# Five V jobs of an attention head placed between its score units, with a lighter weight for a unit

**Profiler page.** How to read it: one execution, slowest core, us unless ns; L and a number is a source line. 1 busy time by engine, 2 the same in 40 slices (tenths; PEclk the granted TensorE clock), 3 DMA queues, 4 the chain that set the end, 5 groups by cost and what they waited for, 6 DMA issues and landing times.

```text
span 1944.1 us, 44887 instructions; the slowest of 8 cores (1935.2 to 1944.1 us)
## 1 busy us (share of the span) xinstructions
PE 1780.4 (92%) x15053; PEld 1132.3 (58%) x15232; DVE 1095.1 (56%) x2476; ACT 1035.6 (53%) x2012; POOL 442.8 (23%) x662
## 2 busy tenths in 40 slices
PE   4668998998999989989989998999998999999999
PEld 3446767767767777677677674444444444444444
DVE  3557868868778678587687693111155333333111
ACT  5777878778778778687777783111143111111000
POOL 4332312323223223132223222332231111110000
PEclk9789999999999999999999998999999999999999
DMA  9212303212113023032122225332196774430333
GB/s 249 98 55 58 68 5 69 55 21 73 34 37 89 2 55 71 2 70 56 20 64 44 34 65 85 44 43 24 21 245 167 93 85 51 44 33 12 109 111 106
DMA packets 138685, 129.66 MB, mean 67 GB/s; under 512 B 70528, under 2 KB 111584, under 8 KB 138464
## 3 DMA queue, kind: packets, MB, share of 16 engines
q0 software_dynamic: 79472, 42.48, 17.1%
q1 hardware_dynamic: 58992, 84.30, 14.6%
HBM read 152.19 MB, written 17.02 MB: 87 GB/s over the span
## 4 chain that ended last, share of the span: by engine, by line
PE 66%; DVE 13%; issue 9%; ACT 5%; DMA 4%; POOL 2%; DVEq 1%; SPq 0%; ACTq 0%; POOLq 0%
PE ps L1431 8%; PE ps L1412 8%; PE ps L1407 8%; PE ps L466 5%; PE ps L491 5%; PE ps L604 4%; PE ps L658 3%; PE ps L1234 3%; PE ps L1230 3%; PE ps L1243 3%; PE ps L1238 3%; DVE arena L892 3%; PE ps L544 2%; PE ps L472 2%; DMA hT<-x_seq 2%
## 5 line engine op out<-in xcount | busy, mean ns | idle before, releaser
L734 ACT ACTIVATE arena<-ps 128x512 bf16<-128x512 f32 (+1 forms) x560 | 307.5, 590 | 53.4 <-PE ps L519 41.8
L544 PE MATMUL ps<-arena 128*128 128x129 bf16 x2240 | 218.5, 221 | 15.4 <-DVE arena L892 12.7
L544 PEld LDWEIGHTS ps<-arena 128*128 128x128 bf16 x2240 | 166.6, 98 | 42.8 <-issue 28.4
L1441 ACT ACTIVATE arena<-ps 128x512 f32<-128x512 f32 x88 | 52.4, 597 | 247.5 <-PE ps L1407 247.5
L515 PE MATMUL ps<-arena 128*128 128x256 bf16 x576 | 155.9, 272 | 25.4 <-ACT arena L734 9.6
L1102 POOL TENSOR_SCALAR arena<-arena 128x128 bf16<-128x128 f32 x256 | 108.7, 443 | 293.0 <-DVE arena L989 250.0
L892 DVE TENSOR_TENSOR arena<-arena 128x1024 bf16<-128x1024 bf16 x216 | 165.2, 766 | 18.0 <-DMA arena<-mask_d 10.8
L1407 PE MATMUL ps<-hT,arena 128*128 128x512 bf16 x692 | 166.6, 381 | 4.0 <-DVE ohgT L1452 3.3
L1412 PE MATMUL ps<-hT,arena 128*128 128x512 bf16 x688 | 164.8, 379 | 0.8
L1107 POOL TENSOR_TENSOR arena<-arena 128x512 f32<-128x512 f32 x64 | 96.2, 1503 | 240.5 <-DVE arena L1008 240.5
L1448 DVE SCALAR_TENSOR_TENSOR arena<-arena,ps 128x512 f32<-128x512 f32 x88 | 60.5, 688 | 153.6 <-ACT arena L1441 153.6
(11 more groups left out here) (187 smaller groups left out, 3485.9 us busy)
## 6 DMA issues: line engine op xcount, KB each, us to landing
arena<-mask_d SPq DMA_DIRECT2D x216, 128.0 KB, 3.1
arena<-w_in POOLq DMA_DIRECT2D x72, 256.0 KB, 5.7
attT<-x_seq SPq DMA_DIRECT2D x16, 512.0 KB, 5.0
ohgT<-x_seq SPq DMA_DIRECT2D x16, 512.0 KB, 5.4
hT<-x_seq SPq DMA_DIRECT2D x16, 512.0 KB, 10.4
out<-hT SPq DMA_DIRECT2D x16, 512.0 KB, 9.3
hT<-out SPq DMA_DIRECT2D x32, 256.0 KB, 3.1
out<-hT SPq DMA_DIRECT2D x32, 256.0 KB, 2.4
```

The costliest lines, as they stand in the source:

```text
L544: mm = pe.matmul(O[:, qi * 130:qi * 130 + 129], P[:, c:c + 128], Vaug[:, 2 * n + r_, 0:129], start=(n == 0 and r_ == 0 and qi == 0), stop= ...
L734: act.activation(out=PT[u % 6][:, 0:w], in_=PS[RB[("u", u)]][:, 0:w], func=AF.Exp).then_inc(S["a_exp"], 1)
```

**Old kernel.**

| what | value |
|---|---|
| median of 3 runs | 1946.35 us |
| profiled execution, its own time | 1945.61 us |
| its span, slowest core (core 0) | 1944.1 us |
| spans of the eight cores | 1935.2 to 1944.1 us |
| granted TensorE clock, mean of core 0 | 0.981 |
| TensorE busy | 1780.4 us (92%) |
| VectorE busy | 1095.1 us (56%) |
| ScalarE busy | 1035.6 us (53%) |
| GpSimd busy | 442.8 us (23%) |

**Computes.**

```python
h = rmsnorm(x, attn_norm_g)
hq, hf, hi, hg, aq, ak, av, gl = split(h @ w_in)
y_hg = hgrn2_mix(hq, hf, hi, hg, lb, hg_out_norm_g) @ w_branch_hg      # 8 heads, recurrence over 4096 tokens
qh, kh, vh = rmsnorm(aq, q_norm_g), rmsnorm(ak, k_norm_g), av          # per head, 128 wide
# MoBA: each query sees its own block of 256 keys (causal) and the 3 best of the earlier blocks by q . mean(k)
p = softmax([q.k own block + bias, q.k chosen blocks + bias])
att = p_own @ v_own + p_past @ v_past
merged = sigmoid(gl0) * y_hg + sigmoid(gl1) * (att @ w_branch_attn)
x = x + merged @ w_out
x = x + (silu(h2 @ w_gate) * (h2 @ w_up)) @ w_down                     # h2 = rmsnorm(x)
```

**Modification.** The head's list of jobs is put in a new order: the first 15 (8 k, 4 q, v 0 to 2) come ahead of the units, and v 3 to 7 are put behind units 8, 22, 36, 48 and 62. The p.v matmuls wait for the V groups that they read, not for all eight. In head 0 the normalisation is interleaved with these first jobs: before with jobs 0 to 15 (six of them v), now with the first 11 (one v). The weight of a unit in `item_table` goes from 0.7 to 0.5. V jobs among the units use the banks 0, 1, 2 alone. The next head's V weights are loaded at unit 64 in place of unit 2. The scaling of the recurrence's state on GpSimd moves from slot 23 to 25 of its schedule.

```diff
--- before.py
+++ after.py
@@ -27,7 +27,7 @@
 NORM_STEPS = 4
 PVLAG = 5
 NCHUNK = 6
-C_U = 0.7
+C_U = 0.5
 T_Z = 0
 T_EU = 3
 T_L1 = 5
@@ -51,7 +51,7 @@
 T_AT = 25
 T_SN = 23
 T_UP = 25
-T_CA = 23
+T_CA = 25
 T_O = 28
 T_SQ = 29
 T_NS = 31
@@ -292,8 +292,10 @@
 
 
     UNITS = [(s_, n) for s_ in range(8) for n in range(2 * s_ + 2)]
-    JOBS = [("k", 0), ("v", 0), ("k", 1), ("v", 1), ("q", 0), ("k", 2), ("v", 2), ("k", 3), ("q", 1), ("v", 3),
-            ("k", 4), ("v", 4), ("k", 5), ("q", 2), ("v", 5), ("k", 6), ("k", 7), ("q", 3), ("v", 6), ("v", 7)]
+    JOBS = [("k", 0), ("v", 0), ("k", 1), ("q", 0), ("k", 2), ("k", 3), ("q", 1), ("k", 4), ("k", 5), ("q", 2),
+            ("k", 6), ("k", 7), ("q", 3), ("v", 1), ("v", 2), ("v", 3), ("v", 4), ("v", 5), ("v", 6), ("v", 7)]
+    NPRE = 15
+    V_AFTER = {8: 15, 22: 16, 36: 17, 48: 18, 62: 19}
     JOB_COST = {"k": 1.95, "q": 1.95, "v": 1.8, "u": C_U, "n": C_N}
     KQ_BEFORE = [sum(1 for kind, _ in JOBS[:x] if kind != "v") for x in range(20)]
     LAG = 3
@@ -308,14 +310,16 @@
     tiles = 4 + LAG
     ITEMS += [(0, "n", t_) for t_ in range(tiles)]
     for h_ in range(H):
-        for x_, (kind, i_) in enumerate(JOBS):
+        for x_, (kind, i_) in enumerate(JOBS[:NPRE]):
             ITEMS.append((h_, kind, x_))
-            if h_ == 0 and x_ + 1 < 20 and JOBS[x_ + 1][0] == "k":
+            if h_ == 0 and x_ + 1 < NPRE and JOBS[x_ + 1][0] == "k":
                 while tiles < 4 * JOBS[x_ + 1][1] + 4 + LAG:
                     ITEMS.append((0, "n", tiles))
                     tiles += 1
         for u_ in range(72):
             ITEMS.append((h_, "u", u_))
+            if u_ in V_AFTER:
+                ITEMS.append((h_, "v", V_AFTER[u_]))
     NORM_END = ITEMS.index((0, "n", 31 + LAG)) + 1
 
     IS_KQ = [(i_[0], i_[2]) if i_[1] in ("k", "q") else None for i_ in ITEMS]
@@ -393,7 +397,7 @@
                 users.append(("mt", 2 * h_ + MASK_TR[x_]))
         else:
             users.append((kind, 20 * h_ + x_))
-            if x_ >= 3:
+            if 3 <= x_ < NPRE:
                 FOUR.add(users[-1])
             if x_ == 2 and h_ > 0:
                 users.append(("tr", 8 * h_ - 1))
@@ -527,8 +531,10 @@
             if n == 0 and s_ >= 2:
                 pe.wait_ge(S["a_tm"], gs - 1)
             if ui == 0:
-                pe.wait_ge(S["v_out"], 8 * h + 8)
+                pe.wait_ge(S["v_out"], 8 * h + 3)
                 pe.wait_ge(S["g_gm"], h + 1)
+            elif s_ >= 3 and n == 2 * s_:
+                pe.wait_ge(S["v_out"], 8 * h + s_ + 1)
             if n >= 2 * s_:
                 pe.wait_ge(S["a_bm"], 16 * h + n + 1)
             elif ui in MASK_AT:
@@ -577,7 +583,7 @@
                         pv(h - 1, ui)
                 if x == 2 and h > 0:
                     tr(8 * h - 1)
-                if x == 19:
+                if x == NPRE - 1:
                     gates(h)
             if pend:
                 sums(12 * pend[0] + KQ_BEFORE[pend[1]])
@@ -745,7 +751,7 @@
                     n = 12 * h + KQ_BEFORE[x]
                     act.wait_ge(S["kq_mm"], n + 1)
                     act.activation(out=sq3[n % 2], in_=PS[bank][:], func=AF.Square).then_inc(S["kq_sq"], 1)
-                if x == 16:
+                if x == 13:
                     act.wait_ge(S["bt_in"], 16 * (h + 1))
                     if h == 0:
                         act.wait_ge(S["gq"], 2)
@@ -1076,13 +1082,13 @@
                     pool.wait_ge(S["n_var"], x + 1)
                     pool.tensor_tensor(out=rs, in0=rs, in1=neghalf[:], op=ALU.pow).then_inc(S["n_rstd"], 1)
             elif kind == "u":
-                if x == 2 and h + 1 < H:
+                if x == 64 and h + 1 < H:
                     pool.wait_ge(S["v_mm"], 8 * h + 8)
                     pool.dma_start(out=Wv, in_=w_cols(C_AV, h + 1)).then_inc(S["wv_in"], 16)
-                if x == 2 and h == 7:
+                if x == 64 and h == 7:
                     pool.wait_ge(S["v_mm"], 64)
                     pool.dma_start(out=W4["g0"][0], in_=w_cols(C_GL, 0)).then_inc(S["g0_in0"], 16)
-            elif x == 17:
+            elif x == 13:
                 pool.wait_ge(S["kq_mm"], 12 * h + 12)
                 if h < 7:
                     pool.dma_start(out=Wk, in_=w_cols(C_AK, h + 1)).then_inc(S["wk_in"], 16)
```

**Outcome.** Slower: a run takes 0.68% more time than it did.

The kernel became slower: 1960.12 us (median of 4 runs; 1946.11 us for the kernel before in the same comparison), ratio 1.0068 with a 95% interval of 1.0051 to 1.0085, or 13 us. Forecast was 1933 us. Medians here count every execution, while ratios and their intervals leave out those in which the cores of one die ran at a lower clock, so a median can lie some us above what its ratio says.

What follows compares the result with a forecast made beforehand. TensorE was taken to set the pace during the eight heads, unevenly. Saving 2.1 us a head, 17 us over eight, less 4 us lost in normalisation, gave 13 us faster: 1933 us, range 1906 to 1951 us.

Steps and rivals of the forecast that it cites:

- the idle time of a head was to fall from 9.0 to 6.9 us: TensorE's idle time in one head's jobs and units together: 9 us before, 6.9 us after, gaps filling only in part.
- The starting values: Per head before: about 60 us of jobs with 1.8 us idle and 65 us of units with 7.2 us idle.
- 2.1 us less: Saving for each head from less TensorE idle time, 17 us over eight heads, up to 40 us if gaps nearly close.
- the two windows with 9 to 9.5 us of 100 idle: Profile windows taken to lie further into the score units, with TensorE idle for 9 to 9.5 of 100 us.
- ScalarE and VectorE would catch up behind a V job: Among the units: a V job needs one ScalarE copy, so exponentials and multiplies catch up; idle about 11% to 6%.
- only 0.6 us more idle a head: Job stretches of a head: 3% idle of about 60 us (1.8 us) before, 5% of 48 us after.
- 15.7 units and 1.1 V jobs a step: Load of one recurrence step with units at weight 0.5, in place of 16.8 units before.
- ScalarE's load: In a recurrence step about the same: 590 ns less per unit leaving, about as much back for a V copy.
- the half that was put down: Normalisation stage: of 9 us of V jobs that leave it, about half come back as a shorter stage.
- the net loss of 4 us: Normalisation stage, where TensorE idles 5 of 20 us: five V jobs leave for the busy part, 4 us lost.
- The state scaling two slots later: Scaling of the recurrence's state: nothing was expected to come from it.
- The way to slower that was named: Three-bank ring for V jobs, later V weights and starved ScalarE add 3 us a head: 1970 us; slower by over 2%: 0.05.

**Why the prediction was wrong.**

**The main cause.** The change forgoes its gain and then loses 13 us (ratio 1.0068), and the two come apart. Putting the five V jobs between the units is worth nothing: with that alone (weight of a unit left at 0.7) the kernel took 1949.0 us, ratio 1.0007. The lighter weight costs the rest: 0.5 on top of it gives 1960.12 us (1.0068), and 0.5 alone in the kernel before gives 1973.64 us (1.0124). Of the cost of the weight on top of the placement, the larger part (0.35 to 0.46 of 0.61%) are the places to which that dealing moves the items inside a recurrence step: with the weight kept at 0.5 and the same number of items in each step, but these dealt anew over the step's 20 slots, it took 1951.69 us (1.0022). The lower figure holds if dealing anew helps at any weight: at 0.7 it gave 0.9996 against 1.0007, with intervals that overlap.

**The step that failed: the idle time of a head was to fall from 9.0 to 6.9 us, and it rose from 9.4 to 10.3 us.** The starting values were right: over seven heads and six cores, TensorE was idle for 7.6 us of a head's unit stretch before (7.2 was assumed) and for 1.8 us of its job stretch (1.8). After the change it was 7.1 us in the units, where 4.5 was forecast, and 3.2 us in the jobs, where 2.4 was forecast. The time between heads grew by 1.2 us a head, where 2.1 us less was forecast. One reading behind it was wrong too, without weight in the sum: the two windows with 9 to 9.5 us of 100 idle do not lie further into the units, as some 30 us of each are a job stretch (core 0 starts jobs at 371.2 us and units at 432.9 us).

**Why V jobs did not fill the unit stretch.** The forecast was that ScalarE and VectorE would catch up behind a V job. The two did become less busy (ScalarE from 86% to 81% of one head's unit stretch on core 5), but TensorE's idle time there was 6.75 and 7.16 us in two heads before and 6.57 and 7.62 us after. So their throughput is not what it waits for. The rows show it waiting for one result at a time, where several units stand behind each other in slots without recurrence matmuls, and a V job helps only what stands right behind it. TensorE's stream in the kernel after, core 5 (start, duration, line, what, count, and in brackets the idle time and who ended it; L495 is a V job, L664 a recurrence projection, L519 and L523 are a unit's q.k, L550 its p.v):

```profile
481.02 1.95 PE L495 MATMUL ps<-arena,hT 128*128 128x128 bf16 x32
482.80 0.61 PE L664 MATMUL ps<-arena,hT 128*128 128x128 bf16 x8
483.25 0.27 PE L519 MATMUL ps<-arena 128*128 128x256 bf16 x1
...
483.81 0.27 PE L519 MATMUL ps<-arena 128*128 128x256 bf16 x1
...
484.78 0.27 PE L519 MATMUL ps<-arena 128*128 128x256 bf16 x1 [0.36 <-ACT arena L740]
...
487.65 0.27 PE L519 MATMUL ps<-arena 128*128 128x256 bf16 x1 [0.48 <-ACT arena L740]
```

Two units follow the V job without a wait, and the third waits again for an exponential to free one of the three score banks, 2 us behind the V job's end. Behind the 40 V jobs between units on this core, TensorE's gaps (time in which the next matmul starts later than in a dense row) are 0.09 us per us in the first 2 us, 0.19 in the next 2 us, and 0.15 on average in the unit stretches. The V job's start-to-start spacing is as before (1.95 us with its tail, 1.78 us to the next matmul, or 56 ns for each of 32). By the Trainium skill, TensorE: Matmul & The Clock Gate, "Wait — 56ns, not 53.3ns?", back-to-back matmuls of 128 columns start 55.6 ns apart at 2.4 GHz; the trace agrees.

**Job stretches were given only 0.6 us more idle a head, and nothing was counted for the start of the units.** Before, all eight V jobs stood in the job stretches and covered waits for the norm chains of the k and q jobs and for the recurrence. With 5 of 8 V jobs gone, idle time of the job stretches rose by 1.4 us a head and their gaps from 14.2 to 27.1 us over seven heads, and those around the first unit from 24.0 to 29.9 us. With the placement alone, gaps in the rest of the units did fall, from 72.6 to 57.4 us, as the forecast wanted; 9.3 us came back in the job stretches and 7.1 us at the unit starts, and the sum hardly moved (110.7 and 112.0 us). With 0.5, half of the gain inside the units is lost as well (64.5 us), and all gaps together are 121.5 us. The waits show what is exposed. First the kernel before, then the one with the placement alone, core 5, what TensorE waited for from 180 to 1130 us (total, times, longest; L515 is a unit's q.k and L498 the gate matmuls of the block selection, which are L519 and L502 in the other two kernels):

```profile
PE ps L515 <- ACT arena L734: 7.9, 15, 1.2
...
PE ps L498 <- DVE arena L847: 4.1, 4, 1.5
```

```profile
PE ps L502 <- DVE arena L853: 6.8, 6, 1.6
...
PE ps L519 <- ACT arena L740: 6.3, 14, 1.0
PE ps L694 <- ACT arena L789: 6.1, 6, 1.3
```

and in the kernel after:

```profile
PE ps L519 <- ACT arena L740: 11.8, 21, 1.1
PE ps L550 <- DVE arena L898: 9.7, 16, 1.2
PE ps L502 <- DVE arena L853: 6.1, 6, 2.1
...
PE ps L628 <- DVE arena L981: 5.2, 8, 1.4
...
PE ps L694 <- ACT arena L789: 4.1, 5, 1.2
```

The waits for an exponential fall from 7.9 to 6.3 us with the placement and rise to 11.8 us with the weight of 0.5. The selection's gate matmuls wait 6.8 and 6.1 us in place of 4.1 us for the last norm of the head. The sum for the recurrence's output norm (L694) waits for the square just ahead of it, which it did not in the kernel before, and L628, the recurrence's A matmul, waits 5.2 us for the copy of its keys (1.6 us before). The waits for an exponential do not explain the cost of the weight by themselves, though: with the steps dealt anew at 0.5 they are longer still, while that kernel's ratio is only 1.0022. There q.k is L530, p.v is L561, and L909 is the mask multiply that was L898:

```profile
PE ps L530 <- ACT arena L751: 13.5, 27, 1.1
...
PE ps L561 <- DVE arena L909: 4.8, 10, 0.7
```

The p.v waits for the mask multiply fell there to 4.8 us, from 9.7 us in the change.

**The weight was taken for a share of load, and it also sets where things meet.** The forecast used 0.5 only to count 15.7 units and 1.1 V jobs a step, and put no cost on it. That count is about right (15.0 units in the table). But each change of the weight moves every item against the 20 slots of the recurrence. Five other ways to deal out the same new order, with weights of 0.5 or 0.7 for the number of items in a step and for their places in it, give 0.9996, 1.0007, 1.0018, 1.0022 and 1.0023; the one of the change gives 1.0068. Neither that two units share a slot nor the share of units in a step explains that by itself: with either of the two put back to 0.7 it is 1.0018 or 1.0023, and with both left at 0.5, dealt anew, it is 1.0022. Which meeting in the steps is at fault was not singled out and stays open.

**The clock, which the forecast did not count.** Over the seven heads TensorE was granted half clock for 17.6 us, before for 6.3 us; gaps that fall into that time are 8.4 and 2.9 us, so at most 5.5 of the 13 us come through the clock. By the rows of the last section it fell where waits had piled up, and with the steps dealt anew at 0.5, and fewer gaps, the time at half clock was 11.4 us.

**What held.** ScalarE's load did not rise (1035.6 us busy before, 1032.5 us after, slowest core of each). The normalisation stage became shorter by 4.0 us where 9 us of V jobs left it, close to the half that was put down; but with head 0 alone in its old order the kernel took 1961.23 us (1.0061), so the net loss of 4 us expected there did not show. The state scaling two slots later in the kernel before gave 1946.25 and 1942.74 us, so no cost shows; with the new order it could not be told apart. The way to slower that was named, 3 us a head from the ring of three banks, the later V weights and a starved ScalarE, came out as 1.2 us a head (948.1 less 939.8 us over seven), and mostly not by those causes: ahead of V jobs TensorE was idle for 1.5 us at most on any core, all told, and ScalarE was less busy than before. What the three banks cost the units was not measured alone. With 4.0 us less in the first stage and 10.7 us more in the last head's units (9 us of them its five V jobs, which in a forecast by stages have to be set against those that left the first stage) that makes 15.0 us at the end of the main stage, against 13 us in the times.

**What to carry to other kernels.**

Work that is moved next to a wait helps the wait behind it only while what it lets the other engines finish lasts, here about two units or 2 us; and it was covering something where it stood. Price both places: look for what the moved work hid, not only for what it will hide. Cut the traces where the work changes (heads, stretches), as windows of fixed time showed a small gain here. When a weight of a hand-made schedule is retuned together with a reordering, time each alone and the same reordering at several weights: the spread between tables (0.9996 to 1.0068 here) can be larger than the effect that is sought. Here no kernel of the new order came out faster than the one before beyond its interval.

**What the runs showed of the hardware.**

TensorE's clock fell to half without any long idle stretch. In the kernel after, core 5, at the start of head 3's units (stretch, its length, busy time by engine, PEclk, DMA share, GB/s), and TensorE's stream there:

```profile
558.00:561.00 3.00, 2.00 (x34) 1.41 (x32) 1.53 (x8) 1.92 (x4) 0.00 (x0) 1.00 0.18 52
561.00:564.00 3.00, 0.76 (x6) 0.36 (x6) 2.56 (x15) 2.50 (x5) 0.62 (x2) 0.94 0.00 0
564.00:567.00 3.00, 2.74 (x17) 1.91 (x18) 2.67 (x8) 0.00 (x0) 1.02 (x3) 0.50 0.01 2
567.00:570.00 3.00, 3.00 (x42) 2.81 (x40) 1.95 (x5) 2.87 (x9) 1.27 (x1) 0.99 0.34 87
```

```profile
561.07 0.27 PE L519 MATMUL ps<-arena 128*128 128x256 bf16 x1 [0.55 <-ACT arena L737]
...
562.07 0.38 PE L509 MATMUL ps<-ident,arena 128*16 128x128 bf16 x4 [0.63 <-ACT arena L740]
564.26 1.01 PE L679 MATMUL ps<-hT,arena 128*128 128x256 bf16 x4 [1.81 <-DVE arena L995]
...
567.35 0.60 PE L688 MATMUL ps<-hT,arena 128*128 128x256 bf16 x4
```

It was busy for 2.00 of 3 us and then 0.76 of 3 us, with no single wait above 1.81 us, and from 564 to 567 us the granted clock was 0.50 (1.2 GHz). Four matmuls of 256 columns (L679) then took 1.01 us, where four at full clock (L688, 567.35 us) took 0.60 us. The longest wait is itself a meeting of the two schedules: VectorE was in the block selection of the new head (L874, L876, L880) and came late to the recurrence's state update (L995), for which the recurrence's next q projection (L679) waits:

```profile
561.11 0.71 DVE L874 MAX8 arena<-arena 128x8 f32<-128x16 f32 x8
561.92 0.29 DVE L876 TENSOR_TENSOR arena<-arena 128x128 f32<-128x128 f32 x1
562.32 0.29 DVE L880 SCALAR_TENSOR_TENSOR arena<-arena 128x128 bf16<-128x128 f32 x1
...
562.87 1.25 DVE L995 SCALAR_TENSOR_TENSOR arena<-arena,ps 128x128 f32<-128x128 f32 x3
```
